# A scan step in another order: the outputs of one chunk between the exponents of the next and the filling work

**Profiler page.** The page is one execution under the profiler, slowest core; times in us unless marked ns, Lnnn a source line. Parts: engine busy times, 40 slices in busy tenths (PEclk is TensorE's granted clock), DMA queues, the critical chain, the costliest instruction groups (busy, mean ns, idle before and its releaser), DMA issues.

```text
span 1340.6 us, 19490 instructions; the slowest of 8 cores (1333.8 to 1340.6 us)
## 1 busy us (share of the span) xinstructions
PE 1034.6 (77%) x5788; PEld 533.0 (40%) x5788; DVE 781.3 (58%) x1131; ACT 587.7 (44%) x1131; POOL 279.4 (21%) x299
## 2 busy tenths in 40 slices
PE   0687978997876677666866586787697799999994
PEld 0444544654433234333434342343343344444442
DVE  5446876675558657753455654276333655555576
ACT  2233232554673567446856534245555111111454
POOL 1025434714023003300141100185300000000000
PEclk9998998999887888778977788799899899999997
DMA  9978644924034204422435860600223272222221
GB/s 161 245 161 119 138 85 85 136 99 123 1 80 100 72 21 108 108 52 70 98 66 108 150 149 1 220 1 1 68 58 63 43 146 47 48 48 39 72 80 78
DMA packets 58259, 119.01 MB, mean 89 GB/s; under 512 B 28464, under 2 KB 38448, under 8 KB 54064
## 3 DMA queue, kind: packets, MB, share of 16 engines
q0 software_dynamic: 8496, 47.39, 21.2%
q1 hardware_dynamic: 49664, 70.39, 19.2%
HBM read 133.29 MB, written 31.85 MB: 123 GB/s over the span
## 4 chain that ended last, share of the span: by engine, by line
PE 45%; DVE 22%; ACT 13%; issue 12%; DMA 7%; DVEq 1%; SPq 0%; ACTq 0%; another core or an unknown queue 0%; POOLq 0%
PE ps L1094 12%; PE ps L789 7%; PE ps L1109 6%; DMA xres<-xin 4%; PE ps L833 3%; PE ps L862 3%; PE ps L955 3%; DVE vs L1910 3%; DVE yv L1459 3%; PE ps L844 2%; ACT L1115 2%; ACT V L1115 2%; ACT junk L1115 1%; DVE Lf L1459 1%; ACT Y L1176 1%
## 5 line engine op out<-in xcount | busy, mean ns | idle before, releaser
L1094 PE MATMUL ps<-yaT,wslot 128*128 128x512 bf16 x768 | 168.9, 380 | 0.0
L789 PE MATMUL ps<-hT,wslot 128*128 128x512 bf16 x576 | 136.0, 398 | 29.2 <-ACT tsA L1115 11.1
L1115 ACT ACTIVATE tuA<-ps 128x512 f32<-128x512 f32 x96 | 57.3, 597 | 185.6 <-PE ps L1094 143.1
L833 PE MATMUL ps<-hT,wslot 128*128 128x512 bf16 x384 | 97.4, 406 | 21.3 <-DVE state L1459 18.8
L1094 PEld LDWEIGHTS ps<-yaT,wslot 128*128 128x128 bf16 x768 | 74.7, 98 | 87.8 <-issue 1.3
L789 PEld LDWEIGHTS ps<-hT,wslot 128*128 128x128 bf16 x576 | 57.7, 102 | 105.3 <-issue 46.0
L1065 PE MATMUL ps<-wslot,yaT 128*128 128x512 bf16 x384 | 87.5, 388 | 14.8 <-ACT yaT L1115 7.7
L405 POOL TENSOR_TENSOR wts<-m16h,wtab 128x640 bf16<-128x640 bf16 x64 | 83.4, 1334 | 63.5 <-DMA xs<-xres 54.5
L1115 ACT ACT_TABLE_LOAD x50 | 64.2, 1283 | 53.5 <-PE ps L1094 18.0
L844 PE MATMUL ps<-rawpad,diagA 128*128 128x256 bf16 (+1 forms) x256 | 55.7, 358 | 39.1 <-DVE state L1459 13.5
L405 POOL TENSOR_TENSOR xD<-x_tok,ad_b 128x256 bf16<-128x256 bf16 x48 | 33.2, 693 | 248.8 <-PE ps L934 248.5
(11 more groups left out here) (235 smaller groups left out, 2045.8 us busy)
## 6 DMA issues: line engine op xcount, KB each, us to landing
wslot<-ada POOLq DMA_DIRECT2D x10, 1024.0 KB, 11.9
wslot<-wug POOLq DMA_DIRECT2D x16, 512.0 KB, 5.1
Y<-Yc SPq DMA_DIRECT2D x8, 784.0 KB, 8.7
Y<-Y SPq DMA_DIRECT2D x8, 784.0 KB, 6.6
xres<-xin SPq DMA_DIRECT2D x12, 512.0 KB, 42.9
wslot<-wglu POOLq DMA_DIRECT2D x8, 768.0 KB, 14.0
yout<-resid SPq DMA_DIRECT2D x12, 512.0 KB, 2.7
xs<-xres SPq DMA_DIRECT2D x8, 512.0 KB, 9.7
```

The source lines that it names most:

```text
L789: i = e.matmul(p, w[:, k, j * 128:(j + 1) * 128], hT[:, k, tb * 512:(tb + 1) * 512], start=(k == 0), stop=(k == 7))
L833: i = e.matmul(p, w1[:, k, jt * 128:(jt + 1) * 128], hT[:, k, tb * 512:(tb + 1) * 512], start=(k == 0), stop=(k == 7))
L1094: i = e.matmul(p, w[:, k, j * 128:(j + 1) * 128], yaT[k // 2][:, k % 2, tb * 512:(tb + 1) * 512], start=(k == 0), stop=(k == 7))
L1115: return e.activation(out, in_, fn, **kw).then_inc(*M.up(sem, done))
```

**Old kernel.**

| what | value |
|---|---|
| median time | 1346.31 us (1346.15 to 1347.73) |
| the profiled execution's own time | 1342.19 us |
| its span, slowest core | 1340.6 us |
| TensorE busy | 1034.6 us (77%) |
| VectorE busy | 781.3 us (58%) |
| ScalarE busy | 587.7 us (44%) |
| GpSimd busy | 279.4 us (21%) |
| chain that ended last | PE 45%, DVE 22%, ACT 13%, issue 12%, DMA 7% |

**Task.**

```python
acs = jnp.cumsum(dt * a_neg, axis=2)
lmat = jnp.exp(jnp.where(tril, acs_i - acs_j, -jnp.inf))
cb = jnp.einsum("bcign,bcjgn->bcijg", cm, bm)
y_diag = jnp.einsum("bcijg,bcijgr,bcjgrp->bcigrp", cb, lmat, xdt)
...
h_final, h_in = lax.scan(step, h0, ...)          # h * decay + chunk state
y_off = jnp.einsum("bcign,bcigr,bcgrpn->bcigrp", cm, jnp.exp(acs), h_in)
y = (y_diag + y_off) of both directions + a_d * x
y = y * silu(z); y = y * rsqrt(mean(y * y) + eps) * a_norm_w
```

**Change tried.** On TensorE, `outputs` of chunk n - 1 moves from behind the fill to a place right after the exponents of chunk n; the overlap of chunk n, now a function `overlaps` of its own, follows it, and then the transposes `channels`. ScalarE takes `channels` ahead of the fill as well. On VectorE, `decayed` and `outputs` become one function `step`, which takes the operations of the two chunks in turns, ahead of the fill; the gate follows as `gate_outputs`.

```diff
 (TensorE, in the loop over n)
             if n < NS:
                 decays(n)
+            if 1 <= n <= NS:
+                outputs(n - 1)
+            if n < NS:
+                overlaps(n)
+            if n % 2 == 1 and 5 <= n <= NS + 3:
+                channels((n - 5) // 2)
...
-            if 1 <= n <= NS:
-                outputs(n - 1)
-            if n % 2 == 1 and 5 <= n <= NS + 3:
-                channels((n - 5) // 2)
 (VectorE)
+        def step(n):
+            m = n - 1
...
+                e.wait_ge(*M.at(("po", m)))
...
+                    tt(by_head(t), by_head(po), wide(E), ALU.mult, ("toff", m), "ssd_dve")
...
+            if n < NS:
+                e.wait_ge(*M.at(("L", n, "b")))
+                tt(Lx["f"][n % 2], Lx["f"][n % 2], Lx["b"][n % 2], ALU.add, ("Ladd", n), "ssd_dve")
+            if m >= 0:
+                e.wait_ge(*M.at(("py", m)))
...
+                    tt(y, ps[M.at_bank(("py", m))][:, 0:256], t[:, 0:256], ALU.add, ("yf", m), "ssd_dve")
...
+                tt(MT[n % 2], Lx["f"][n % 2].rearrange("p (r i) -> p r i", r=4), over_four(ps[M.at_bank(("py", n))][:, 256:384]), ALU.mult,
+                   ("MT", n), "ssd_dve")
+            if m >= 0 and c >= 4:
+                e.wait_ge(*M.at(("yf", m)))
+                tt(y, y, t[:, 256:512], ALU.add, ("yv", m), "ssd_dve")
...
 (VectorE, in the loop over n)
+            if n <= NS:
+                step(n)
             if n % 2 == 0 and 4 <= n <= NS + 2:
                 normed((n - 4) // 2)
+            if 1 <= n <= NS:
+                gate_outputs(n - 1)
             if n < NS:
                 if k == 0:
                     state_in(g)
-                decayed(n)
...
-            if 1 <= n <= NS:
-                outputs(n - 1)
```

More of the change, by code:

```diff
@@ L907, in decays, with overlaps @@
                          start=False, stop=True).then_inc(*M.up("seg_mm", ("seg", n, d)))
+        def overlaps(n):
+            g, c = divmod(n, 12)
             pc, _ = open_bank(("py", n), ("py read", n), pool="py")
-            if k == 0:
+            if c == 0:
                 e.wait_ge(*M.at(("xa", g, 3, 3)))
@@ L1734, in chunk_states @@
             tt(state[(k + 1) % 2], tF, p, ALU.add, ("in", g, k + 1), "state_dve")
[L1737 to L1759, removed]
+        def step(n):
+            m = n - 1
+            g, c = divmod(m, 12)
+            v = m % 2
+            if m >= 0:
+                po, E, t, y = ps[M.at_bank(("po", m))], two_dirs(tab[:, c, 0:32], g), toff[v], yv[m % 4]
@@ new lines, in step @@
+                if m >= 2:
+                    e.wait_ge(*M.at(("yv", m - 2)))
+                if c >= 4:
+                    tt(by_head(t), by_head(po), wide(E), ALU.mult, ("toff", m), "ssd_dve")
+                else:
+                    tt(t[:, hsl].rearrange("p (r q) -> p r q", r=4), po[:, hsl].rearrange("p (r q) -> p r q", r=4),
+                       E[:, d, :].unsqueeze(2).broadcast_to([128, 4, 64]), ALU.mult, ("toff", m), "ssd_dve")
+            if n < NS:
+                e.wait_ge(*M.at(("L", n, "b")))
+                tt(Lx["f"][n % 2], Lx["f"][n % 2], Lx["b"][n % 2], ALU.add, ("Ladd", n), "ssd_dve")
@@ new lines, in step @@
+            if m >= 0:
+                e.wait_ge(*M.at(("py", m)))
+                e.wait_ge(*M.at(("toff", m)))
+                if m >= 4:
+                    e.wait_ge(*M.at(("ynb", m - 4)))
+                    e.wait_ge(*M.at(("ysq", m - 4)))
+                if c >= 4:
+                    tt(y, ps[M.at_bank(("py", m))][:, 0:256], t[:, 0:256], ALU.add, ("yf", m), "ssd_dve")
+                else:
+                    tt(y, ps[M.at_bank(("py", m))][:, 0:256], t[:, hsl], ALU.add, ("yv", m), "ssd_dve")
+                M.note("ssd_dve", ("py read", m))
@@ new lines, in step @@
+            if n < NS:
+                e.wait_ge(*M.at(("Ladd", n)))
+                e.wait_ge(*M.at(("CB", n)))
+                if n >= 2:
+                    e.wait_ge(*M.at(("py", n - 2)))
+                tt(MT[n % 2], Lx["f"][n % 2].rearrange("p (r i) -> p r i", r=4), over_four(ps[M.at_bank(("py", n))][:, 256:384]), ALU.mult,
[3 more added lines that the diff above has]
+                tt(y, y, t[:, 256:512], ALU.add, ("yv", m), "ssd_dve")
@@ L1779, in outputs, with gate_outputs @@
+        def gate_outputs(n):
+            g, c = divmod(n, 12)
+            u = 6 * g + c // 2
             e.wait_ge(*M.at(("yv", n)))
-            u = 6 * g + k // 2
             e.wait_ge(*M.at(("zs", u)))
-            tt(y, y, zs[:, u % 4, (k % 2) * 256:(k % 2) * 256 + 256], ALU.mult, ("yz", n), "ssd_dve")
+            tt(yv[n % 4], yv[n % 4], zs[:, u % 4, (c % 2) * 256:(c % 2) * 256 + 256], ALU.mult, ("yz", n), "ssd_dve")
         def normed(q):
```

**Predicted.** The prediction took the scan to be bound by handing steps round between engines, none full, with TensorE idle 149 us. Its terms, 40.5 - 13 + 3, gave about 30 us: 1316 us, range 1292 to 1342, faster 0.79.

**Outcome.** The edit saved 0.83% of the run time.

| | before | after |
|---|---|---|
| median time | 1346.23 us | 1335.97 us |
| ratio, 95% interval | | 0.9917 (0.9897 to 0.9937) |
| profiled execution's own time | 1342.19 us | 1336.39 us |
| its span, slowest core | 1340.6 us | 1334.8 us |

The kernel became faster by about 10 us, a third of the 30 us forecast.

What follows compares the result with a forecast made beforehand.

Steps and rivals of the forecast that it cites:

- the sum: In the scan: 40.5 us of TensorE waits won, 13 us given back, 3 us from the clock; net about 30 us.
- No engine is full, and the time goes in handing a step round: In the scan, engines keep fixed orders and none is full; TensorE's idle 149 us are what can be won.
- TensorE's waits for VectorE's addition (25.2 us) and of the transposes (15.3 us) go: In the scan, overlap products' waits for their bank and transposes' waits for VectorE's copies lie on the path: 40.5 us.
- The term of the transposes: In the scan, transposes would read what a previous step finished, no longer waiting for VectorE's copies of fill results: 15.3 us.
- The gain was put down to TensorE's order: In the scan, output products ahead of the fill let VectorE's addition finish a whole fill before its bank is wanted.
- Given back: VectorE's 2.0 us of work ahead of state updates, 1.2 us covered, leaves 0.8 us in 16 steps: 13 us.
- The strongest way to the other side: All 2.0 us in 16 updating steps add 32 us; old waits reappear at ScalarE's results: about 1360 us; slower 0.13.
- A little more clock: In the scan, fewer gaps should lift the granted clock of 0.83 a little, counted as 3 us.

**Why the prediction expected three times the gain.**

The main cause: the sum counted waits of TensorE that would go as time that would be won, but TensorE ran from them into other waits. Its idle time in the scan did not fall (148.9 us before, 160.1 us after, on the slowest core). The largest of these other waits is for VectorE's state updates, which empty the PSUM banks of the filling work: VectorE takes them only behind a wait for ScalarE's exponents. TensorE's waits for the updates and the state copies grew from 36.2 to 53.3 us. With the updates put ahead of VectorE's step they were 4.8 us and the kernel took 1292.3 us (one execution), against 1336.0 us for the change and 1346.2 us before. It is mostly the wait and not the work that holds the updates: with the output work still ahead of them but the two operations that need the exponents behind them, the kernel took 1303.3 us. The wait stood ahead of the updates in the kernel before as well; so it is less a new cost than the reason why the gain did not come through.

Point by point:

- *No engine is full, and the time goes in handing a step round.* Right. The 1292.3 us kernel does the same arithmetic in another order of VectorE alone.
- *TensorE's waits for VectorE's addition (25.2 us) and of the transposes (15.3 us) go, and 40.5 us are won.* Right as waits: 0 and 3.9 us were left. Wrong as a price, and this is the first step that failed. In the 31 steps without state updates 28.7 us of these waits lay (mean of the cores) and 18.9 us were won. The term of the transposes was worth next to nothing: with them put back behind the filling work the kernel took 1336.8 us, 0.8 us more; their wait came back (24.1 us), and TensorE's waits for ScalarE's copy of them shrank instead (30.2 to 17.0 us). In the 16 steps with state updates 12.0 us of the addition's waits went, and the steps still grew from 185.0 to 192.6 us.
- *The gain was put down to TensorE's order.* Only half the matter. With TensorE's and ScalarE's new order and VectorE's old one the kernel took 1343.0 us, and TensorE waited 17.7 us for the scaling that frees the bank of the output products. The other 31 steps got shorter only in kernels whose VectorE scales ahead of its wait for the exponents (283 to 288 us, against 301 to 303 us where it scales behind).
- *Given back: 2.0 us of output work ahead of the state updates, 0.8 us net in 16 steps, 13 us.* This is the second step that failed. TensorE's waits for the updates and state copies grew by 17.1 us. The work itself was rather counted too high: taking it from ahead of the updates shortens these 16 steps by about 9.2 us with the wait for the exponents still there (192.6 to 183.4) and by about 5.0 us without it (158.1 to 153.1). What the sum left out is the wait inside the interleaved step, which the updates inherit: putting only the two operations that need the exponents behind the updates took these steps from 192.6 to 158.1 us and the kernel from 1336.0 to 1303.3. The copy of a group's first state had stood ahead of that wait before the change; behind it, at one turn, VectorE waited 7.46 us for the exponents and TensorE 9.22 us for the copy, and the three turns grew from 38.3 to 52.7 us. The copy alone put back ahead brought little (1334.6 us), since TensorE then waited 8.42 us at the next bank, for the first update.
- *The strongest way to the other side, 32 us more at the updates and the old waits back at ScalarE's results.* It named both parts, but as additions to each other; they are one wait, and it was not large enough to turn the sign. Its 1360 us do not follow from its own numbers: 32 us on 1346 with nothing won make 1378.
- *A little more clock, 3 us.* The direction was right: the scan's granted clock went from 0.82 to 0.845 as a mean over the cores. TensorE's busy time for the same matmuls fell by 20.0 us (338.4 to 318.4), which is more than the whole gain. How much of it is the clock and how much the closer order no run separates, so no run shows the 3 us; but the reason given for them, fewer gaps, did not come about, as TensorE's idle time rose.

The Trainium skill's page "PSUM — Partial Sum Buffer" (section "Engine vs sequencer instructions") says that the queues of ScalarE and VectorE are strictly first in, first out. The trace agrees: the copy's input was ready at 433.1 us and it ran at 443.70, with the engine idle for 7.46 us of that time in front of an operation listed earlier.

Not explained is also a small part of the missing gain: in the change and in all six experiments the scan began 2.7 to 4.6 us later than in the trace of before (312.2 to 314.1 us against 309.5, mean of eight cores), though the work ahead of it is the same. No run here tells why.

**What to carry to other kernels.**

When the order of an engine's list is changed, look for the operation in it that waits longest for another engine, and ask of everything behind it who needs it: the wait is inherited by all of it. Work that frees a buffer for the engine that sets the pace belongs ahead of such a wait, even when other work of 2 to 3 us still stands before it. A wait that is removed counts as gain only up to the next thing that the waiting engine needs, so follow the list one item further before adding the wait to a sum, and afterwards compare the engine's whole idle time and not only the waits that were aimed at.

**What the hardware showed that was not expected.**

A VectorE operation that needs the result of the one just before it starts later than one that doesn't. In the step of the kernel before, the product MT starts 0.93 us after the addition that it reads (444.30 and 445.23); in the interleaved step an independent addition starts 0.61 us after the same one (440.70 and 441.31). The waits of the scan, first before, then after the change:

```profile
DVE MT L1459 <- DVE Lf L1459: 11.0, 46, 0.2
DVE yv L1459 <- DVE toff L1459: 11.0, 41, 0.6
DVE yv L1459 <- DVE yv L1459: 8.7, 48, 0.5
```

```profile
DVE yv L1464 <- DVE yv L1464: 2.8, 16, 0.2
...
DVE yv L1464 <- DVE toff L1464: 0.2, 1, 0.2
DVE MT L1464 <- DVE Lf L1464: 0.2, 1, 0.2
```

Taking two chunks in turns saves VectorE some 27 us of idle time (11.0 + 11.0 + 8.7 - 2.8 - 0.2 - 0.2). It is not what made the kernel faster: the kernel of 1303.3 us has its decays and its outputs apart again and its MT waits 11.6 us in 47 times. The Trainium skill's page "VectorE: DVE Perf Modes" (section "The DRAIN you can't avoid") finds that copies take the same time with a semaphore after each as with one after the last only, so that the semaphore costs nothing extra; it does not say whether its copies read one another. Here, where an operation reads the result of the one just before, the trace shows about 0.3 us more (0.93 against 0.61).
